# The opening of a one-layer hybrid diffusion block: when the modulation loads begin, and where x's second 512 tokens stand among the weight loads

## Chip, cores and metric

The kernel runs on the eight cores of one Trainium2 chip. Each core works on its own 1536 tokens (two prompts of 256 tokens and one latent grid of 1024) with all of the weights. The metric is the device time of the slowest core in microseconds.

## What is computed

One layer of an adaLN-modulated backbone: a half-step SwiGLU FFN, a mixer (gated linear attention heads and Mamba-2 heads), a second half-step FFN, and a final norm. The change touches the start of the first FFN:

```python
mod = silu(c) @ w_mod + b_mod                 # 9 x 1024 columns; shift, scale, gate for three sublayers
sh1, sc1, g1, sh2, sc2, g2, sh3, sc3, g3 = split(mod, 9)
h = rmsnorm(x, norm_ffn1) * (1 + sc1) + sh1
g, u = split(h @ ffn1_w_in, 2)                # 1024 -> 2 x 2816
x = x + 0.5 * g1 * ((silu(g) * u) @ ffn1_w_out)
h = rmsnorm(x, norm_mix) * (1 + sc2) + sh2
...
```

## The kernel before

**Tiling.** x lies transposed in SBUF (`xT`, 8 feature tiles k of 128 by 1536 tokens, float32), its normed and modulated form in `hT` (bfloat16). Tokens go in three tiles t of 512; t = 0 are the prompts, t = 1 and 2 the latent grid. `ffn1_w_in` comes in 11 blocks b, each with the columns of two g tiles and two u tiles (jj = 0, 1); in this text block b = 0 is weight block one, b = 1 block two, b = 2 block three. `w_mod` comes in 18 blocks; the first four (modulation blocks 0 to 3) hold the shift and scale of the first norm.

**Five instruction streams by hand.** Each engine has its own program (`pe_prog` for TensorE, `act_prog` for ScalarE, `dve_prog` for VectorE, `pool_prog` for GpSimd, `sp_prog` for the sync queue), in a fixed order; engines wait for each other by semaphores. `at(name, ...)` gives the semaphore and the count to wait for, `inc` and `dma` raise it (a DMA by 16). GpSimd issues all weight loads (float32 in HBM, bfloat16 in SBUF). They go into four slots in rotation (`slots.take`): a load waits until the last reader of the block that had its slot before is done. So modulation blocks 0 to 3 take slots 0 to 3, weight blocks one to three take slots 0 to 2 and wait for the matmuls of modulation blocks 0 to 2, `f_mod`. The sync queue loads x, the constants (`consts`, 704 KB) and four small one-row tables (`rows`).

**The opening.** The sync queue issues the two halves of x's first 512 tokens (`x_tile(0)`, feature tiles 0 to 3 and 4 to 7), then consts, then the four rows. GpSimd waits for consts and for both halves, and issues the four modulation loads. It then waits for `bcT` (the row tables spread over all partitions), issues four small loads, and weight block one. When weight block one has landed, the sync queue issues x's second 512 tokens; GpSimd issues blocks two and three behind these, and when block three has landed the sync queue issues x's third 512 tokens, for which GpSimd waits before modulation block 4.

**TensorE's order.** It spreads the row tables (L1033, one tile of 256 columns, one of 80), sums the squares of t = 0 over the features (`norm_sums(0, 0)`, 8 matmuls at L591), does the modulation blocks 0 to 3 (L573, 32 matmuls each with 2 columns), and then `ffn(0)`. Its order is `FF_IN[0]`: for t = 0, 1, 2 the six tiles of blocks b = 0, 1, 2, then the other blocks with all t. A tile (b, jj, t) is 16 matmuls of 128 x 512 at L606, eight for g and eight for u. `norm_sums(0, 1)` stands behind the third tile (n = 2), `norm_sums(0, 2)` behind the ninth; tile n = 6 is the first of t = 1 and needs `hT` of t = 1.

**ScalarE's and VectorE's order.** ScalarE squares x of t = 1 (L1074, 8 instructions) ahead of the Silu of tile n = 1 (L1110), and does the rstd of t = 1 (L1078, L1080) and the modulated `hT` (L1085, 8) ahead of the Silu of tile n = 3. VectorE multiplies Silu by u (L1386) and scales x by rstd (L1373, 8) behind tile n = 2. The squares of all eight feature tiles wait for both halves of x.

Of the kernel before, what the change touches and what calls it, by code (L numbers as in the profile page):

```python
# [25 lines left out]
class Signals:  # L26
# [18 lines left out]
    def inc(self, name, *key):  # L45
        return self._up(1, name, key)

    def dma(self, name, *key):
        return self._up(16, name, key)

    def at(self, name, *key):
        value = self.table[(name,) + key] if self.table else 1
        return self._sem(name), value
# [50 lines left out]
def view(sb, off, nelem, dt):  # L104
    a = sb[:, off // 4:(off + nelem * _esize(dt)) // 4]
    return a if dt == F32 else a.bitcast(dt)
# [25 lines left out]
def program(table):  # L132
# [38 lines left out]
    with contextlib.ExitStack() as es:  # L171
# [3 lines left out]
        at, inc, dma = sig.at, sig.inc, sig.dma  # L175
# [78 lines left out]
        slots = Slots(table.get("slots", {}))  # L254
# [810 lines left out]
        def act_prog(e):  # L1065
            def norm_squares(i, t, sq, ks=range(8)):
                if t > 0:
                    e.wait_ge(*at("f_ss", i, t - 1))
                for k in ks:
                    if i == 0:  # L1070
                        e.wait_ge(*at("x%d" % t, 1))
                    elif i > 0:
                        e.wait_ge(*at("xres", *last_xres(i, k, t)))
                    e.activation(sq[:, k], xT[:, k, t * 512:(t + 1) * 512], AF.Square).then_inc(*inc("sq", i, t, k))  # L1074
# [14 lines left out]
            def norm_mod(i, t):  # L1089
                norm_squares(i, t, sq8)  # L1090
                norm_rstd(i, t)
                norm_apply(i, t)

            def ffn(i):
                if i == 2:
                    e.wait_ge(*at("hT", 2, 1, 7))
                for n, (b, jj, t) in enumerate(FF_IN[i]):
                    if i == 0 and n in (1, 7):
                        norm_squares(0, 1 if n == 1 else 2, sq8)
                    if i == 0 and n in (3, 9):  # L1100
                        norm_rstd(0, 1 if n == 3 else 2)
                        norm_apply(0, 1 if n == 3 else 2)
                    if i == 2 and n == 4:
                        norm_rstd(2, 2)
                        norm_apply(2, 2)
                        e.wait_ge(*at("hT", i, 2, 7))
                    e.wait_ge(*at("f_g", i, b, jj, t))
                    if n >= 3:
                        e.wait_ge(*at("actT", i, *FF_IN[i][n - 3]))
                    e.activation(tmp[n % 3], banks.of("g", i, b, jj, t), AF.Silu).then_inc(*inc("sgt", i, b, jj, t))  # L1110
# [159 lines left out]
            e.wait_ge(*at("rt", 1))  # L1270
            e.activation(scT, cols[:, 72:88], AF.Silu).then_inc(*inc("scT"))
            norm_squares(0, 0, sq8)
            norm_rstd(0, 0)
            e.wait_ge(*at("bcT", 1))
# [537 lines left out]
        def pool_prog(e):  # L1812
            def load(key, src, until):
                i, waits = slots.take(key, until)
                for w in waits:
                    e.wait_ge(*w)
                e.dma_start(out=view(sb, slot_off[i], src.shape[1], BF16), in_=src).then_inc(*dma("slot%d" % i, key))  # L1817

            def mod(hb):
                load(("mod", hb), w_mod[hb], ("f_mod", hb))  # L1820

            def ffn(i):
                wi, wo = f_in[i], f_out[i]
                for b in range(11):
                    if (i, b) == (0, 1):
                        e.wait_ge(*at("x1", 1))
                    load(("in", i, b), wi[b], ("f_u", i, b, 1, 2))
                    if (i, b) == (0, 2):
                        e.wait_ge(*at("x2", 1))
                    for hb in mod_after_in(i, b):  # L1830
                        mod(hb)
                for m in range(8):
                    load(("out", i, m), wo[m], ("f_o", i, m, 2))
                    if mod_after_out(i, m):
                        mod(mod_after_out(i, m))

            def ssd(M, g):
                w, NCK = M.w, M.NCK

                def weighted_x(i):  # L1840
                    for si, d, c, on in M.steps(i):
                        if on:
                            if i > 0:
                                e.wait_ge(*at("f_rec", w, g, si, d, i - 1))
                            e.tensor_tensor(v3(M.T_xw[si][d]), v3(M.x_tok[:, c, :]), bc3(M.SM[:, d, 2, c, :]), ALU.mult) \  # L1845
                                .then_inc(*inc("xw", w, g, si, d, i))

                e.wait_ge(*at("wdt", w, g, 1))
                e.wait_ge(*at("xtok0", w, g, NCK - 2))
                e.wait_ge(*at("xtok1", w, g, NCK - 1))  # L1850
                e.wait_ge(*at("btok", w, g, NCK // 4 - 1))
                for i in range(M.nstep):
                    weighted_x(i)

            def wout(M, part):
                for blk in range(2):
                    load(("wo", M.w, part, blk), w_out[part // 2 + blk],
                         ("f_o", 1, M.w, part, (blk + 1) * 4 - 1, M.NTL - 1))

            def gate_weight(M, h):  # L1860
                for c4 in range(M.NCK // 4):
                    e.wait_ge(*at("rs", M.w, h, M.last_value(range(c4 * 4, c4 * 4 + 4))))
                    r4 = M.rs[h % 2][:, c4 * 4:c4 * 4 + 4, :]
                    ins = e.tensor_tensor(r4, r4, gnw_bc.unsqueeze(1).to_broadcast([128, 4, 256]), ALU.mult)  # L1864
                ins.then_inc(*inc("rsw", M.w, h))

            e.wait_ge(*at("consts"))
            e.wait_ge(*at("x0", 1))
            for hb in range(4):
                mod(hb)  # L1870
            e.wait_ge(*at("bcT", 1))
            e.wait_ge(*at("bcT", 0))
            for d in range(2):
                e.dma_start(out=wa2[32 * d:32 * d + 16, :], in_=w_a2[d]).then_inc(*dma("wa2", 2 * d))
                e.dma_start(out=wa2[32 * d + 16:32 * d + 17, :], in_=b_a[d:d + 1, :]).then_inc(*dma("wa2", 2 * d + 1))
            ffn(0)
            for M in MIX:
                w, NCK, NTL = M.w, M.NCK, M.NTL
                load(("lr", w), w_lr[0], ("f_dtp", w))
                def ssd_loads(g):  # L1880
                    load(("X", w, g), w_x[g], ("f_xc", w, g, 3, NTL - 1))
                    load(("BC", w, g), w_bc[g], ("f_xc", w, g, 5, NTL - 1))

                def gla_loads(h):
                    load(("A", w, h), w_a[h], ("f_k", w, h, NTL - 1))
                    load(("B", w, h), w_b[h], ("f_vr", w, h, M.vr_order[-1]))

                gla_loads(0)
                gla_loads(1)
                for h in range(4):  # L1890
                    gate_weight(M, h)
                    if h < 2:
                        gla_loads(h + 2)
                    elif h == 2:
                        ssd_loads(0)
                    else:
                        wout(M, 0)
                for g in range(2):
                    if g == 1:
                        ssd_loads(1)  # L1900
                    load(("Z", w, g), w_z[g], ("f_bz", w, g, NCK - 1))
                ssd(M, 0)
                wout(M, 4)
                if M.is2d:
                    slots.take(("yt0", w), ("f_o", 1, w, 4, 7, 0))
                ssd(M, 1)
            ffn(2)


        def sp_prog(e):  # L1910
            def x_tile(t):
                for half in range(2):
                    e.dma_start(out=xT[:, 4 * half:4 * half + 4, t * 512:(t + 1) * 512],
                                in_=xin[t, :, 2048 * half:2048 * half + 2048].rearrange("p (k n) -> p k n", k=4)) \
                        .then_inc(*dma("x%d" % t, half))

            e.dma_start(out=cols, in_=rt[:, 0:240]).then_inc(*dma("rt", 0))
            e.dma_start(out=snwT, in_=rt[:, 240:248]).then_inc(*dma("rt", 1))
# [1 line left out]
            e.dma_start(out=cst, in_=consts_d).then_inc(*dma("consts"))  # L1920
            for n, (lo, src) in enumerate(((0, gnw), (256, dsk), (272, dtb), (304, alog))):
                e.dma_start(out=rowtab[0:1, lo:lo + src.shape[1]], in_=src).then_inc(*dma("rows", n))
            e.wait_ge(*slots.landed(("in", 0, 0)))
            x_tile(1)
            e.wait_ge(*slots.landed(("in", 0, 2)))
            x_tile(2)
# [41 lines left out]
        with nc.Block() as block:  # L1968
            block.tensor(pe_prog)
            block.scalar(act_prog)  # L1970
            block.vector(dve_prog)
            block.gpsimd(pool_prog)
            block.sync(sp_prog)
# [96 lines left out]
```

## Time and profile before

| | |
|---|---|
| median of 3 runs | 1487.61 us (1487.42 to 1487.76) |
| profiled execution, its own time | 1488.83 us |
| its span on the slowest core (7) | 1487.2 us |
| spans of the eight cores | 1476.9 to 1487.2 us |
| TensorE busy, on core 7 | 1327.9 us (89%) |
| ScalarE / VectorE / GpSimd busy | 626.4 / 603.4 / 131.6 us |
| loads of w_mod, ffn_w_in and x | 1024 KB in SBUF each (x: per half) |

The profile is of one execution, and its rows are of core 7 if no other is named. Times are from the start of the span. In the rows, PE is TensorE, PEld its weight loads, ACT ScalarE, DVE VectorE, POOL GpSimd, and an engine name with a q behind it (SPq, POOLq) is its queue as issuer of DMAs. "ns" stands only where it is said, else numbers are microseconds. A line such as `16.04 9.86 DMA SB<-w_mod` in the chain means that the end of the kernel hung for 9.86 us from 16.04 on this transfer, from its issue to its landing.

### The profile page before, as it was taken

What the parts mean: (1) busy time and instruction counts of PE and PEld (TensorE: products, weight loads), DVE (VectorE), ACT (ScalarE), POOL (GpSimd) and SP (SyncE); (2) the same over time, 40 slices, a digit from 0 to 9 for tenths busy, and PEclk for the clock granted to TensorE, in tenths of its full rate; (3) what the DMA queues carried; (4) which work ended last, traced back from release to release, by engine and by line L of the source; (5) the groups of instructions that cost most, each with busy time, mean ns of one, the idle gap of its engine ahead of it and who ended that gap; (6) DMA issues with size and microseconds to landing.
All of it is one profiled execution on the core that took longest, in us unless ns stands there. A gap on an engine that the chain in (4) does not pass through costs nothing.

```text
span 1487.2 us, 25256 instructions; the slowest of 8 cores (1476.9 to 1487.2 us)
## 1 busy us (share of the span) xinstructions
PE 1327.9 (89%) x8780; PEld 680.2 (46%) x8780; DVE 603.4 (41%) x1134; ACT 626.4 (42%) x1470; POOL 131.6 (9%) x158
## 2 busy tenths in 40 slices
PE   1399999999989888779888899898799999999998
PEld 1144444444434445444444445554554444444445
DVE  2032221111247736556666443855865222211124
ACT  2362111100367637725677516866758211110014
POOL 1000000000001112201011102204000000000000
PEclk8599999999999999989899899999999999999999
DMA  7836447555154673221222232110104333212213
GB/s 157 168 95 113 86 86 142 102 99 95 32 89 80 125 137 71 62 48 32 51 50 51 58 72 72 30 30 1 30 2 85 58 57 57 48 27 51 41 48 142
DMA packets 24451, 107.11 MB, mean 72 GB/s; under 512 B 2663, under 2 KB 6152, under 8 KB 16136
## 3 DMA queue, kind: packets, MB, share of 16 engines
q0 software_dynamic: 13664, 85.24, 31.6%
q1 hardware_dynamic: 10664, 20.25, 3.9%
q8 instruction: 75, 1.23, 0.3%
q14 instruction: 48, 0.39, 0.1%
HBM read 180.23 MB, written 10.49 MB: 128 GB/s over the span
## 4 chain that ended last, share of the span: by engine, by line
PE 71%; ACT 9%; issue 7%; DVE 6%; DMA 4%; POOL 2%; DVEq 0%; ACTq 0%; SPq 0%; POOLq 0%
PE PS L573 34%; PE PS L606 29%; ACT SB L1215 3%; DMA SB<-ffn_w_in 2%; PE PS L827 2%; POOL SB L1845 2%; DVE SB L1678 1%; DMA SB<-consts 1%; PE PS L591 1%; DMA SB<-w_mod 1%; PE PS L661 1%; DVE SB L1373 1%; DMA SB<-xin 1%; ACT SB L1074 1%; ACT L1120 1%
## 5 line engine op out<-in xcount | busy, mean ns | idle before, releaser
L573 PE MATMUL PS<-SB 128*128 128x512 bf16 (+5 forms) x3770 | 627.2, 321 | 49.7 <-DMA SB<-w_mod 22.9
L606 PE MATMUL PS<-SB 128*128 128x512 bf16 x2112 | 463.8, 382 | 14.9 <-DMA SB<-ffn_w_in 10.6
L573 PEld LDWEIGHTS PS<-SB 128*128 128x128 bf16 x3770 | 301.5, 99 | 346.7 <-issue 79.9
L606 PEld LDWEIGHTS PS<-SB 128*128 128x128 bf16 x2112 | 207.3, 98 | 266.5 <-issue 23.2
L1386 DVE TENSOR_TENSOR SB<-SB,PS 128x512 bf16<-128x512 f32 x132 | 89.9, 687 | 366.1 <-PE PS L606 337.5
L1110 ACT ACTIVATE SB<-PS 128x512 f32<-128x512 f32 x132 | 77.8, 597 | 336.2 <-PE PS L606 336.2
L1379 DVE SCALAR_TENSOR_TENSOR SB<-PS,SB 128x512 f32<-128x512 f32 x95 | 71.0, 750 | 201.6 <-PE PS L573 201.4
L1215 ACT ACTIVATE SB<-PS,SB 128x128 f32<-128x128 f32 x384 | 108.0, 380 | 15.9 <-DVE SB L1678 8.4
L1678 DVE TENSOR_TENSOR SB<-SB 128x512 bf16<-128x512 f32 x96 | 71.0, 742 | 28.0 <-ACT SB L1215 28.0
L1074 ACT ACTIVATE SB<-SB 128x512 bf16<-128x512 f32 x72 | 39.4, 616 | 95.8 <-DVE SB L1379 83.4
L1085 ACT ACTIVATE SB<-SB 128x512 bf16<-128x512 f32 x72 | 51.7, 801 | 33.3 <-DVE SB L1359 24.8
L1845 POOL TENSOR_TENSOR SB<-SB 128x512 bf16<-128x512 bf16 x44 | 54.0, 1255 | 95.3 <-DVE SB L1601 62.5
L1373 DVE TENSOR_TENSOR SB<-SB 128x512 f32<-128x512 f32 x72 | 45.8, 687 | 28.0 <-ACT SB L1080 27.7
L1321 ACT ACTIVATE SB<-PS 128x512 bf16<-128x512 f32 x24 | 14.3, 596 | 99.1 <-PE PS L661 99.1
L895 PE MATMUL PS<-SB 128*128 128x128 bf16 x384 | 54.3, 222 | 0.0
L897 PE MATMUL PS<-SB 128*128 128x128 bf16 x384 | 54.3, 222 | 0.0
L1817 POOL DMA_DIRECT2D SB<-ffn_w_in x22 | 11.7, 533 | 388.5 <-PE PS L606 267.7
L897 PEld LDWEIGHTS PS<-SB 128*128 128x128 bf16 x384 | 38.1, 99 | 12.0 <-issue 1.1
L1864 POOL TENSOR_TENSOR SB<-SB 128x1024 bf16<-128x1024 bf16 x12 | 25.5, 2134 | 202.4 <-ACT SB L1137 202.4
L955 PE MATMUL PS<-SB 128*128 128x64 bf16 x384 | 27.3, 194 | 16.6 <-DVE SB L1678 16.0
L892 PE MATMUL PS<-SB 128*128 128x512 bf16 x96 | 37.3, 388 | 3.7 <-ACT SB L1215 3.3
L1152 ACT ACTIVATE SB<-SB 128x256 bf16<-128x256 f32 x80 | 35.2, 499 | 11.3 <-DVE SB L1534 10.5
(170 smaller groups left out, 1105.0 us busy)
## 6 DMA issues: line engine op xcount, KB each, us to landing
SB<-ffn_w_in POOLq DMA_DIRECT2D x22, 1024.0 KB, 9.0
SB<-w_mod POOLq DMA_DIRECT2D x18, 1024.0 KB, 12.4
SB<-ffn_w_out POOLq DMA_DIRECT2D x16, 704.0 KB, 7.1
SB<-w_b POOLq DMA_DIRECT2D x8, 1024.0 KB, 9.2
SB<-w_out POOLq DMA_DIRECT2D x8, 1024.0 KB, 9.2
SB<-xin SPq DMA_DIRECT2D x6, 1024.0 KB, 8.1
y<-SB SPq DMA_DIRECT2D x12, 512.0 KB, 2.7
SB<-w_a POOLq DMA_DIRECT2D x8, 512.0 KB, 6.8
```

What stands on the lines that cost most here:

```text
L573: ins = e.matmul(out, lhsT, rhs, start=(i == 0), stop=(i == last))
L606: ins = e.matmul(bk, sv[:, k, c0:c0 + 128], hT[:, k, t * 512:(t + 1) * 512], start=(k == 0), stop=(k == 7))
L895: e.matmul(o_, M.dtah[:, c, c0 + h4:c0 + h4 + 1].to_broadcast([128, 128]), TRIb[d], start=False, stop=False)
L897: ins = e.matmul(o_, M.dtal[:, c, c0 + h4:c0 + h4 + 1].to_broadcast([128, 128]), TRIb[d], start=False, stop=(h4 == 3))
L1074: e.activation(sq[:, k], xT[:, k, t * 512:(t + 1) * 512], AF.Square).then_inc(*inc("sq", i, t, k))
L1110: e.activation(tmp[n % 3], banks.of("g", i, b, jj, t), AF.Silu).then_inc(*inc("sgt", i, b, jj, t))
L1215: ins = e.activation(M.T_eL[ui % 2][:, h4, :], banks.of("bb", w, g, u)[:, h4 * 128:(h4 + 1) * 128], AF.Exp, bias=M.SM[:, d, 0, c, hh:hh + 1])
L1373: e.tensor_tensor(tmp_of(i, n), xT[:, k, t * 512:(t + 1) * 512], rstd_of(i, t), ALU.mult) \
L1379: e.scalar_tensor_tensor(xs, banks.of("o", *key), gatT[:, i, m, v:v + 1], xs, ALU.mult, ALU.add) \
L1386: e.tensor_tensor(actT[:, 2 * b + jj, t * 512:(t + 1) * 512], tmp[n % 3], banks.of("u", i, b, jj, t), ALU.mult).then_inc(*inc("actT", i, b ...
L1678: e.tensor_tensor(M.T_scr[ui % 2], M.T_eL[ui % 2], M.CB[:, c, :].unsqueeze(1).to_broadcast([128, 4, 128]), ALU.mult).then_inc(*inc("scr", ...
L1845: e.tensor_tensor(v3(M.T_xw[si][d]), v3(M.x_tok[:, c, :]), bc3(M.SM[:, d, 2, c, :]), ALU.mult) \
```

## The change

Four edits. The two halves of each x tile get semaphores of their own (`xa0`, `xb0`, ...). GpSimd's first modulation load waits for the first half of x's first tokens alone, and no longer for consts and the second half. GpSimd no longer waits for x's second tokens ahead of weight block two. And the sync queue issues x's second tokens when weight block two has landed, where it was weight block one. ScalarE's squares still wait for both halves.

```diff
@@ act_prog, norm_squares
                     if i == 0:
-                        e.wait_ge(*at("x%d" % t, 1))
+                        e.wait_ge(*at("xa%d" % t))
+                        e.wait_ge(*at("xb%d" % t))
@@ pool_prog, ffn
                 for b in range(11):
-                    if (i, b) == (0, 1):
-                        e.wait_ge(*at("x1", 1))
                     load(("in", i, b), wi[b], ("f_u", i, b, 1, 2))
                     if (i, b) == (0, 2):
-                        e.wait_ge(*at("x2", 1))
+                        e.wait_ge(*at("xa2"))
+                        e.wait_ge(*at("xb2"))
@@ pool_prog
-            e.wait_ge(*at("consts"))
-            e.wait_ge(*at("x0", 1))
+            e.wait_ge(*at("xa0"))
             for hb in range(4):
                 mod(hb)
@@ sp_prog, x_tile
-                        .then_inc(*dma("x%d" % t, half))
+                        .then_inc(*dma(("xa%d", "xb%d")[half] % t))
@@ sp_prog
-            e.wait_ge(*slots.landed(("in", 0, 0)))
+            e.wait_ge(*slots.landed(("in", 0, 1)))
             x_tile(1)
```

GpSimd's queue at the start of the program, before. `w_mod` are the modulation blocks, `gla_w_a` and `gla_b_a` the four small loads, the three `ffn_w_in` are weight blocks one to three; `s_x1` is raised by x's second tokens:

```order
L1817 DMA SB<-w_mod 128x4096 [waits s_consts,s_x0]
L1817 DMA SB<-w_mod 128x4096 x3
L1874 DMA SB<-gla_w_a 16x512 [waits s_bcT]
L1875 DMA SB<-gla_b_a 1x16x32
L1874 DMA SB<-gla_w_a 16x512
L1875 DMA SB<-gla_b_a 1x16x32
L1817 DMA SB<-ffn_w_in 128x4096 [waits s_f_mod]
L1817 DMA SB<-ffn_w_in 128x4096 [waits s_x1,s_f_mod]
L1817 DMA SB<-ffn_w_in 128x4096 [waits s_f_mod]
L1817 DMA SB<-w_mod 128x4096 [waits s_x2,s_f_mod]
```

The same stretch after the change:

```order
L1818 DMA SB<-w_mod 128x4096 [waits s_xa0]
L1818 DMA SB<-w_mod 128x4096 x3
L1873 DMA SB<-gla_w_a 16x512 [waits s_bcT]
L1874 DMA SB<-gla_b_a 1x16x32
L1873 DMA SB<-gla_w_a 16x512
L1874 DMA SB<-gla_b_a 1x16x32
L1818 DMA SB<-ffn_w_in 128x4096 [waits s_f_mod] x3
L1818 DMA SB<-w_mod 128x4096 [waits s_xa2,s_xb2,s_f_mod]
```

No instruction has changed its place; two waits for transfers of the sync queue are gone, and three weight blocks now wait for the modulation blocks alone.

The sync queue's first DMAs before; slot 0 is raised by weight block one, slot 2 by block three:

```order
L1913 DMA SB<-xin 128x4x512 x2
L1920 DMA SB<-consts 128x1408
L1922 DMA SB<-gla_norm_w 1x256
L1922 DMA SB<-d_skip 1x16
L1922 DMA SB<-dt_bias 1x32
L1922 DMA SB<-a_log 1x32
L1913 DMA SB<-xin 128x4x512 [waits s_slot0]
L1913 DMA SB<-xin 128x4x512
L1913 DMA SB<-xin 128x4x512 [waits s_slot2]
```

and after:

```order
L1912 DMA SB<-xin 128x4x512 x2
L1919 DMA SB<-consts 128x1408
L1921 DMA SB<-gla_norm_w 1x256
L1921 DMA SB<-d_skip 1x16
L1921 DMA SB<-dt_bias 1x32
L1921 DMA SB<-a_log 1x32
L1912 DMA SB<-xin 128x4x512 [waits s_slot1]
L1912 DMA SB<-xin 128x4x512
L1912 DMA SB<-xin 128x4x512 [waits s_slot2]
```

The order is the same here too; x's second tokens now wait for slot 1, weight block two.

## Rows read from the trace of the kernel before

**Rows 1.** The page: busy time (share, instructions); chain by engine; issues by tile.

```profile
PE 1327.9 (89%) x8780; PEld 680.2 (46%) x8780; DVE 603.4 (41%) x1134; ACT 626.4 (42%) x1470; POOL 131.6 (9%) x158
...
PE 71%; ACT 9%; issue 7%; DVE 6%; DMA 4%; POOL 2%; DVEq 0%; ACTq 0%; SPq 0%; POOLq 0%
...
SB<-w_mod POOLq DMA_DIRECT2D x18, 1024.0 KB, 12.4
```

**Rows 2.** Chain that ended last, in order of time: start, duration, what.

```profile
1.96 0.42 SPq L1913
...
2.98 12.38 DMA SB<-consts
...
16.04 9.86 DMA SB<-w_mod
...
27.58 24.29 DMA SB<-ffn_w_in
...
52.38 8.98 DMA SB<-xin
...
61.98 10.37 DMA SB<-ffn_w_in
...
72.58 6.46 PE PS L606 x16
...
80.77 20.72 PE PS L606 x96
```

**Rows 3.** Spans and granted clock of three cores.

```profile
core 1: 1479.0 us, clock 0.977
...
core 6: 1477.7 us, clock 0.968
core 7: 1487.2 us, clock 0.961
```

**Rows 4.** Timeline of core 6: start, duration, what [idle before, releaser].

```profile
58.39 1.06 POOL L1817 DMA_DIRECT2D SB<-ffn_w_in  x2 [32.17 <-DMA SB<-xin]
...
66.21 6.41 PE L606 MATMUL PS<-SB 128*128 128x512 bf16 x16 [6.68 <-DMA SB<-ffn_w_in]
```

**Rows 5.** DMA issues of 0:2.4 and 2.4:2.9, the halves: us to landing last.

```profile
SB<-xin SPq DMA_DIRECT2D x1, 1024.0 KB, 7.6
...
SB<-xin SPq DMA_DIRECT2D x1, 1024.0 KB, 11.3
```

**Rows 6.** DMA packets of all queues from 16.0 to 18.2.

```profile
DMA packets 0, 0.00 MB, mean 0 GB/s; under 512 B 0, under 2 KB 0, under 8 KB 0
```

**Rows 7.** DMA by queue, 12.5 to 16.0: packets, MB, share (q1: sync queue).

```profile
q1 hardware_dynamic: 137, 0.58, 41.9%
```

**Rows 8.** DMA by queue, 468 to 470 (q0: GpSimd's loads; q1: state stores).

```profile
q0 software_dynamic: 46, 0.38, 100.0%
q1 hardware_dynamic: 46, 0.05, 8.5%
```

**Rows 9.** Timeline of core 7, opening; columns as in rows 4.

```profile
16.13 1.53 PE L1033 MATMUL PS<-SB 1*128 1x256 f32 x4 [16.13 <-DMA SB<-a_log]
...
17.60 3.24 PE L591 MATMUL PS<-SB 128*128 128x512 bf16 x8
...
46.74 0.99 PE L573 MATMUL PS<-SB 128*128 128x2 bf16 x32 [5.95 <-DMA SB<-w_mod]
...
52.12 9.90 PE L606 MATMUL PS<-SB 128*128 128x512 bf16 x32 [4.38 <-ACT SB L1085]
...
61.45 4.26 ACT L1074 ACTIVATE SB<-SB 128x512 bf16<-128x512 f32 x8 [3.79 <-DMA SB<-xin]
...
84.42 5.75 ACT L1085 ACTIVATE SB<-SB 128x512 bf16<-128x512 f32 x8 [0.96 <-DVE SB L1373]
...
93.52 4.25 ACT L1074 ACTIVATE SB<-SB 128x512 bf16<-128x512 f32 x8
```

**Rows 10.** Windows, core 7: busy by engine, then granted clock, DMA share, GB/s.

```profile
72.60:79.00 6.40, 6.40 (x17) 2.36 (x18) 0.00 (x0) 0.60 (x1) 0.00 (x0) 0.55 0.68 131
```

## Prediction, made before the changed kernel had run

> **What bounds the kernel now.** I read the views in this order: the page's busy shares and chain, the chain of the first 135 us in order of time, the spans of all cores, the timeline of the same stretch, and last the DMA packets by queue. TensorE is busy 1327.9 us and carries 71% of the chain [rows 1]: after the opening this kernel is TensorE work end to end, so whatever moves the opening moves the end by as much. The opening itself is no TensorE work. Its chain [rows 2] goes consts landing (2.98 + 12.38 = 15.36), four w_mod blocks issued from 16.04 (the first lands at 25.90), weight block one, landed at 27.58 + 24.29 = 51.87, then x's second 512 tokens (52.38 + 8.98 = 61.36), then weight block two (61.98 + 10.37 = 72.35). From 72.58 on TensorE has no gap: one tile (a pair of g and u, 16 matmuls), the sums of squares of the second tokens (norm_sums(0,1)), and from 80.77 96 matmuls without a break. So the chain is one of transfers issued one behind the other, with the DMA engines empty between them, and the mark to watch is the end of norm_sums(0,1), 80.77.
>
> The cores do not agree [rows 3]: 7 ends at 1487.2, 1 and 6 at 1479.0 and 1477.7. Core 6 issues weight block two at 58.39 and not at 61.98, and has it at 66.2 and not at 72.35 [rows 2, 4]; most of the distance arises in the very stretch that the change touches. The slow cores set the time, and they have the most to win.
>
> **The change, part by part.**
>
> (a) *w_mod loads wait for the first half of x's first tokens alone.* That half lands 7.6 us behind its issue at 1.96, at about 9.5 [rows 2, 5]; consts landed at 15.36. GpSimd took 0.7 us from there to its first issue (16.04), so that issue moves to 10.2, by 5.8 us. Not all of it is gained, since what is still to come on the sync queue then shares the DMA engines. The first bytes of a load come about 2.3 us after its issue (until 18.2 no packet moved, [rows 6]), so at 12.5, and at that time 0.58 MB of x, consts and small rows are left [rows 7]; at 2.1 MB in 8.98 - 2.3 = 6.7 us, the rate of x's second tokens, that is 1.9, say 2.0 us. Net: 3.8 us.
>
> What stood behind the wait that is gone: consts and the small rows, now in competition. One queue's small packets and the other's 8 KB packets (0.38 MB in 46) go one for one, 46 against 46 in 2 us [rows 8]. 137 small ones are left at 12.5 [rows 7], 8.6 per DMA engine. A block of 1024 KB [rows 1] is 8 large ones per engine in 6.5 us (below), so a turn costs 0.8 us, and some 0.25 for the small packet: 8.6 turns are 9 us, and the engine that carries the four one-row loads may need 17 turns, 18 us. The rows then land between 22 and 31 instead of 16. Behind them TensorE does the row broadcast (1.5 us), norm_sums(0,0) (3.2) and the first modulation block (1.0) [rows 9], and GpSimd issues weight block one 0.6 us later, at 28 to 37. It is needed in the queue 2.3 us before the fourth w_mod block is through, at 39.3, so this costs nothing, with a cover of 2 us in the worse case. The first tokens' norm is covered too: the fourth w_mod block was used at 46.74 [rows 9] and will be at about 42.
>
> The Trainium skill (DMA: Bandwidth & Descriptors, section Queues, rings and completion order) says that a DMA engine drains a whole packet of typically some 9 to 17 descriptors from one ring before it turns to the next. By that rule consts' eight pieces per engine would go in one turn, the small rows would be there by about 17, and the rival on starvation below would have no chance. The trace has as many packets of one queue as of the other within 2 us, which fits single turns better, so I keep that rival.
>
> (b) *Weight blocks two and three no longer wait for x's second tokens.* Their slots come free with modulation blocks 1 and 2, long before block one lands, so all seven loads stand in the queue without a gap. The rate when all cores stream: w_mod block one landed at 25.90, weight block one at 51.87, four blocks later, 6.49 us each [rows 2]. The first takes 9.86 us from its issue. Sum for block three: 10.2 + 9.86 + 2.0 + 6 x 6.49 = 61.0; block two at 54.5, block one at 48.0 (51.87 before).
>
> (c) *x's second tokens are issued when block two has landed*, at 54.5 instead of 51.94. Their first bytes come at about 57 and share with block three, whose large packets take most of the engines; the rest follows alone. All that is queued must be through by 61.0 + 6.7 = 67.7; with the second half of x's first tokens as the dear end (11.3 us from issue [rows 5], less 2.3) at 70.0; if x takes a larger share earlier, at 66. I take 68.2, near the first, since the dear end includes the start of the program. Third tokens: issued at 61.0, landed by 76; their squares began at 93.52 before [rows 9], so there is nothing there.
>
> (d) *What TensorE does.* First tiles from 48.3 for 9.9 us, as before [rows 9], to 58.2; then the third tile, which no longer waits for block two, to about 62. Then norm_sums(0,1), which stands ahead of the fourth tile, waits for the squares. They begin at 68.3 and take 4.26 us [rows 9], its last matmul follows 0.25 us later: 72.8. So a 10 us wait for block two turns into a 7 us wait for x. Against 80.77 that is **8.0 us** earlier.
>
> (e) *What is late next.* Two small terms. Behind the wait of before the granted clock was 0.55, mostly the lower level of 1.2 GHz [rows 10], and one tile took 6.46 us where a tile of the next 96 matmuls takes 20.72 / 6 = 3.45 [rows 2]: 3 us of loss that 80.77 includes. After the change a tile comes only behind norm_sums(0,1), whose eight matmuls go at the pace of ScalarE (0.53 us) and may be paid at the lower clock for free. The tiles after it lose between 0 and 3 us; I take 1.5. And from norm_sums(0,1) to the last hT of the second tokens it was 84.42 + 5.75 - 80.77 = 9.4 us [rows 2, 9], against 10.4 for the three tiles that cover it; two Silus of 0.6 us now stand ahead of it, as they wait behind the late squares: 10.6, so 0 to 0.3 us. Sum: 8.0 - 1.5 - 0.3 = **6.2 us**.
>
> From there all is as before, 1487.2 - 80.8 = 1406 us of TensorE-bound work. The profiled execution took 1488.83 us with a span of 1487.2; the median of the runs is 1487.61. Forecast: 1487.6 - 6.2 = **1481.4 us**. The fast cores win little (core 1 ends at 1479.0), so a gain over about 8 us would not show in full.
>
> **The rivals.**
>
> *x comes in earlier.* It takes half of the bytes beside block three and lands near 65.5; norm_sums(0,1) ends near 70. The cores that are fast today then set the end, at about 1478.5. For it: the first bytes are due 4 us before block three is through. Against it: one 8 KB packet for each small one [rows 8]. Chance 0.12.
>
> *The stream is slower than 6.5 us per block.* All cores now pull without a pause. Core 7's block two took 10.37 us from its issue where core 6's took 7.8 [rows 2, 4], so a block can cost 2.5 us more. If the six blocks behind the first take 7.4 us each, x lands 5.5 us later and the gain is 0.7: within 0.2%, 1486.9. Chance 0.17.
>
> *The small rows starve.* TensorE takes the modulation blocks only behind the row broadcast. Every microsecond that the rows land after 33 (39.3 less 6.3 for TensorE and GpSimd) opens a hole in the queue and moves blocks one to three and x with it; from 39 the kernel is slower than before, from 42 measurably. The last needs over 28 turns on one engine: if the first bytes of w_mod came with half of x's 32 pieces per engine outstanding, 16 + 17 = 33 turns, 35 us, rows at 47: 8 us slower, 1495.6. Against it: 12.5 is where the second half is all but through [rows 7]. Chance 0.08.
>
> *It doesn't do what it says*, that is, TensorE still waits for a weight block behind x: excluded by the order of GpSimd's instructions, in which no wait for x stands ahead of the three blocks any more.
>
> **How the numbers follow.** The likeliest case (0.63) has 1479 to 1484.5. A measurement of this kernel can tell about 0.2% (3.0 us) from no change. Faster by more than that: 0.63 + 0.12 = 0.75; within: 0.17; slower: 0.08. The range takes in the first rival and most of the second: 1478.0 to 1486.5.
>
> **What would show it.** In the profile after: the first w_mod issue at about 10.2 (a); consts landing after 16 and before 25, small rows before 33 (a); blocks one, two, three landing near 48, 54.5, 61 (b); the wait of TensorE for block two gone, and in its place norm_sums(0,1) waiting for ScalarE's squares, these for x, until about 68 (c, d); end of norm_sums(0,1) near 73 (d); the tile behind it at 3.5 to 6.5 us (e); the slow cores nearer to the fast ones. I am wrong if blocks take over 7.2 us each, if the rows land after 33, or if x lands after 72.

## The result, and the profile after

The changed kernel takes 1481.28 us (median), the kernel before 1487.78 us beside it; the ratio is 0.9954, with a 95% interval of 0.9942 to 0.9966. The forecast was 1481.4 us. Some executions of both kernels were disturbed over a whole die (1587 to 1600 us); all ratios here are made without such executions, and where a median contains them the ratio is the number to read.

First the page of the kernel after, to be laid beside [rows 1]: span and busy time.

```profile
span 1479.5 us, 25279 instructions; the slowest of 8 cores (1474.7 to 1479.5 us)
...
PE 1329.4 (90%) x8780; PEld 681.1 (46%) x8780; DVE 603.5 (41%) x1134; ACT 626.4 (42%) x1470; POOL 131.6 (9%) x158
```

TensorE does the same work (1329.4 against 1327.9 us busy) in a span that is 7.7 us shorter. It is idle time that has gone. The spans of the cores, in which the slowest is now core 1, not core 7:

```profile
core 1: 1479.5 us, clock 0.972
...
core 7: 1476.6 us, clock 0.968
```

Core 7 won 10.6 us, core 1 lost 0.5 [rows 3]. That is not a matter of these two cores. In the profiled execution of before, one core of each pair (0 and 1, 2 and 3, 4 and 5, 6 and 7) is late: cores 0, 2, 5 and 7 end at 1483.7 to 1487.2 us, the others at 1476.9 to 1479.0. So it is in all 38 executions of the kernel before that count in the ratios of the experiments: the two cores of a pair differ by 2.9 to 9.3 us, 6.3 in the mean, and which of them is late changes. In the changed kernel's eight such executions (these and the ones run again below) they differ by at most 4.1 us. So the change takes the late core of each pair down to the early one, and the early ones win little. What makes one core of a pair late is not shown by any run.

The chain that ended last, on core 1, in order of time (start, duration, what), is what answers to [rows 2]:

```profile
1.98 7.65 DMA SB<-xin
...
10.90 17.18 DMA SB<-w_mod
...
29.78 23.58 DMA SB<-ffn_w_in
...
53.87 11.97 DMA SB<-xin
...
66.69 4.14 PE PS L591 x8
70.84 21.87 PE PS L606 x96
```

Consts have left the chain, and so has the weight block that stood behind x. It goes from the first half of x by w_mod and weight block two (landed 29.78 + 23.58 = 53.36) to x's second tokens (53.87 + 11.97 = 65.84) and by norm_sums(0,1) to 70.84, where it was 80.77. The timeline of core 1 gives the rest; an entry in brackets is the idle time ahead and who ended it:

```profile
10.24 2.25 POOL L1818 DMA_DIRECT2D SB<-w_mod  x4 [9.54 <-DMA SB<-xin]
...
16.35 1.54 PE L1033 MATMUL PS<-SB 1*128 1x256 f32 x4 [16.35 <-DMA SB<-a_log]
...
22.45 0.99 PE L573 MATMUL PS<-SB 128*128 128x2 bf16 x32 [1.04 <-DMA SB<-w_mod]
...
46.93 12.46 PE L606 MATMUL PS<-SB 128*128 128x512 bf16 x48 [5.70 <-DMA SB<-ffn_w_in]
...
65.92 4.27 ACT L1075 ACTIVATE SB<-SB 128x512 bf16<-128x512 f32 x8 [13.26 <-DMA SB<-xin]
66.69 4.14 PE L591 MATMUL PS<-SB 128*128 128x512 bf16 x8 [7.30 <-ACT SB L1075]
...
92.55 1.89 PE L591 MATMUL PS<-SB 128*128 128x512 bf16 x8
```

Three tiles (48 matmuls) now run in one piece from 46.93 to 59.4; then TensorE waits 7.30 us for ScalarE's squares, which wait for x. The windows of core 1 (busy time of PE, PEld, DVE, ACT, POOL, then granted clock, DMA share, GB/s) show the same three stretches:

```profile
59.40:66.70 7.30, 0.01 (x1) 0.04 (x1) 0.00 (x0) 0.78 (x2) 0.00 (x0) 0.75 1.04 352
66.70:70.70 4.00, 4.00 (x9) 0.94 (x10) 0.00 (x0) 4.00 (x9) 0.00 (x0) 0.51 0.84 290
70.70:92.70 22.00, 22.00 (x98) 9.75 (x97) 9.45 (x15) 17.39 (x27) 0.53 (x1) 0.94 0.29 49
```

While TensorE is idle the DMA engines are full (share 1.04). That speaks for a wait for bytes and not for a late issue; the run with x free, below, tests it. The norm sums run at 0.51, nearly all at 1.2 GHz, and the 96 matmuls behind them take 21.87 instead of 20.72 us.

Last, the queues from 12.5 to 16.0, where [rows 7] had 137 packets of the sync queue alone:

```profile
q0 software_dynamic: 43, 0.35, 58.6%
q1 hardware_dynamic: 149, 0.63, 48.8%
```

The sync queue has moved its rest (149 packets) in this stretch although w_mod packets now come beside it. But most of it went ahead of them. The last two microseconds, 14 to 15 and 15 to 16:

```profile
q0 software_dynamic: 18, 0.15, 83.0%
q1 hardware_dynamic: 25, 0.08, 24.5%
...
q0 software_dynamic: 22, 0.18, 106.6%
q1 hardware_dynamic: 9, 0.00, 0.9%
```

From 12.5 to 14.0 it was 115 packets of the sync queue beside 3 of w_mod, from there 34 beside 40. The row tables land at 16.35 (16.13 before), not between 22 and 31 as forecast.

### The profile page after: what moved, and what is told of

It is laid out like the page before. It is cut to its first block, busy times and chain, and to the rows that moved or that the text cites. A ratio compares the mean times of both kernels' runs of the same rounds, so it can differ in the third digit from the quotient of the medians.

```text
span 1479.5 us, 25279 instructions; the slowest of 8 cores (1474.7 to 1479.5 us)
## 1 busy us (share of the span) xinstructions
PE 1329.4 (90%) x8780; PEld 681.1 (46%) x8780; DVE 603.5 (41%) x1134; ACT 626.4 (42%) x1470; POOL 131.6 (9%) x158
## 4 chain that ended last, share of the span: by engine, by line
PE 72%; ACT 9%; issue 6%; DVE 6%; DMA 4%; POOL 2%; DVEq 0%; ACTq 0%; SPq 0%; POOLq 0%
PE PS L573 35%; PE PS L606 30%; ACT SB L1216 3%; PE PS L827 2%; POOL SB L1845 2%; DMA SB<-ffn_w_in 2%; DMA SB<-xin 1%; DMA SB<-w_mod 1%; DVE SB L1679 1%; PE PS L591 1%; PE PS L661 1%; DVE SB L1374 1%; DVE SB L1645 1%; ACT L1121 1%; ACT SB L1153 1%
## 6 DMA issues: line engine op xcount, KB each, us to landing
SB<-w_out POOLq DMA_DIRECT2D x8, 1024.0 KB, 10.2
```

## The experiments

All are edits of the changed kernel, and ratios are to the kernel before on the same chip.

**One half alone.** The change has two parts; each was run without the other.

> Half of the change: the modulation loads begin behind the first half of x's first tokens, but the order is the old one (weight block one, x's second tokens, blocks two and three). Theory (two gains that add up, each from DMA engines that no longer stand empty): first modulation issue near 10, block one landed near 47, x's second tokens near 56.5, block two near 66, and the end of norm_sums(0,1) 4 to 5 us ahead of the kernel before (80.8 on its slow core), time 1483 to 1484. Rival (the early start is given back, since the rest of the opening is one transfer behind the other and the cores only collide more): less than 1.5 us, 1486 to 1488.

```diff
                 for b in range(11):
+                    if (i, b) == (0, 1):
+                        e.wait_ge(*at("xa1"))
+                        e.wait_ge(*at("xb1"))
                     load(("in", i, b), wi[b], ("f_u", i, b, 1, 2))
...
-            e.wait_ge(*slots.landed(("in", 0, 1)))
+            e.wait_ge(*slots.landed(("in", 0, 0)))
             x_tile(1)
```

Measured: ratio 0.9981 (0.9971 to 0.9991), 1486.19 us. The chain of its slowest core:

```profile
48.64 10.26 DMA SB<-xin
...
59.51 11.19 DMA SB<-ffn_w_in
...
78.75 20.72 PE PS L606 x96
```

Block one landed at 48.1, 3.7 us ahead of before. But the x transfer then took 10.26 us, not 8.98, and block two 11.19, not 10.37 [rows 2], so, with a third tile 0.4 us shorter, only 2.0 of the 3.7 us are left at the end of norm_sums(0,1) (78.75 against 80.77). My theory of 4 to 5 us was too high, and the time lies where the rival had it, although by ratio it is a gain of 2.8 us and not of less than 1.5. A head start in a chain of single transfers is partly given back.

> The other half: weight blocks two and three ahead of x's second tokens, but the modulation loads wait for consts and both halves of x's first tokens as before. Theory: first modulation issue at 16, block one near 52, block two near 58.5, x's second tokens near 70.5, end of norm_sums(0,1) near 75.5, time 1482.5 to 1484.5. Together with the other half it must give the 6.5 us of the whole change, up to a cap where cores other than today's slow ones set the end. Rival (the reorder alone is the whole gain): 1481.5 or less.

```diff
+            e.wait_ge(*at("consts"))
             e.wait_ge(*at("xa0"))
+            e.wait_ge(*at("xb0"))
             for hb in range(4):
                 mod(hb)
```

Measured: ratio 0.9979 (0.9970 to 0.9989), 1485.83 us. The chain of its slowest core:

```profile
35.30 23.85 DMA SB<-ffn_w_in
...
59.67 11.92 DMA SB<-xin
...
76.66 10.27 PE PS L606 x44
```

Block two landed at 59.15, x at 71.6, and norm_sums(0,1) ended at 76.66, one microsecond behind the expectation. The time is above the expected 1482.5 to 1484.5 too, and the rival, for which this half is the whole gain, is out. The halves give 2.8 and 3.1 us, 5.9 together, the whole 6.8 (0.46% of 1488): they add up within their intervals, and neither is the whole gain.

**The small packets beside large ones.** Here the modulation loads wait for nothing, so that all of x's first tokens, consts and the rows run beside them.

> The changed kernel with no wait at all ahead of the modulation loads, so that they run beside all of x's first tokens, consts and the small rows. It prices the rival on starvation. Theory (one large packet of GpSimd's queue for each small one of the sync queue): the 41 turns and more that x, consts and rows need per DMA engine last until the modulation blocks are all through, near 36; the rows land near 40, TensorE's first modulation block comes near 47, block one lands near 57, end of norm_sums(0,1) near 80, time near 1490. Rival (the two queues share by bytes, or the sync queue, being first, goes through unhindered): rows by 25, block one near 45, end of norm_sums(0,1) below 70, time 1480 or less.

```diff
-            e.wait_ge(*at("xa0"))
             for hb in range(4):
                 mod(hb)
```

Measured: ratio 1.0021 (1.0011 to 1.0031), 1492.38 us, slower than the kernel before although its loads start 14.5 us sooner. The packets by queue from 14 to 34 us, and then the chain, both on its slowest core:

```profile
q0 software_dynamic: 388, 2.90, 87.0%
q1 hardware_dynamic: 386, 0.77, 14.1%
```

```profile
41.68 1.53 PE PS L1033 x4
...
46.74 0.85 PE PS L573 x32
...
48.99 16.25 DMA SB<-ffn_w_in
65.75 13.14 DMA SB<-xin
79.75 4.22 PE PS L591 x8
```

388 packets against 386 in 20 us: one for one, and since the one kind has 8 KB and the other 2 KB, the sync queue gets a fifth of the bytes. The row broadcast starts at 41.68, released by consts and not by the rows, the first modulation block comes at 46.74, and weight blocks can be issued only then. So the starvation that was a rival of the forecast is real when the large loads are there first; the expected chain (rows near 40, modulation near 47, norm_sums(0,1) to 80) is off by 1.7 us for the row broadcast and by 4 for the sums.

**How the landing of x sets the end.** The changed kernel was run again beside three others.

> The changed kernel as it is, on the same chip as the next three, to compare them with. Both theories expect the ratio of the first measurement, 0.9954 within 0.0015, and on the slowest core the end of norm_sums(0,1) near 71.

Measured: ratio 0.9950 (0.9931 to 0.9970), 1481.3 us. ScalarE's squares on core 7, as the base of the next three (on this core and on the slowest, 4, x has landed at 67.4, 1.6 us later than in the first measurement, and the time is the same):

```profile
67.42 4.26 ACT L1075 ACTIVATE SB<-SB 128x512 bf16<-128x512 f32 x8 [13.29 <-DMA SB<-xin]
...
72.21 21.60 PE L606 MATMUL PS<-SB 128*128 128x512 bf16 x96
```

> The changed kernel with x's second tokens issued one block later still, when block three has landed. In the changed kernel x's first bytes came at 57.7, just as block three ended at 59, so issuing it with block two's landing buys hardly more than the latency. Theory (the landing of x sets the end of the opening, microsecond for microsecond): x lands 3 to 4 us later, near 69.5, end of norm_sums(0,1) near 74.5, time 3 to 4 us above the changed kernel. Rival (x's landing is covered by the blocks): no change within 1 us.

```diff
-            e.wait_ge(*slots.landed(("in", 0, 1)))
+            e.wait_ge(*slots.landed(("in", 0, 2)))
             x_tile(1)
```

Measured: ratio 0.9978 (0.9967 to 0.9988), 1485.72 us, 4.4 us above the changed kernel. Its slowest core, 6:

```profile
72.45 4.26 ACT L1075 ACTIVATE SB<-SB 128x512 bf16<-128x512 f32 x8 [18.42 <-DMA SB<-xin]
...
77.24 18.06 PE L606 MATMUL PS<-SB 128*128 128x512 bf16 x82
```

x lands 5.0 us later, the tile behind norm_sums(0,1) starts 5.0 us later, and the time is 4.4 us longer: nearly one for one, and both more than the 3 to 4 us expected. x's landing is the end of the opening.

> The changed kernel with x's second tokens issued when block one has landed, and block three not held back. Theory (small packets get one turn for each large one, as in the run with no wait): beside blocks two and three x gets about 12 of its 66 turns per DMA engine in 12 us and the rest alone behind them, so that it lands near 64 to 65, 1 to 2 us ahead of the changed kernel; end of norm_sums(0,1) near 69.5, time 1 to 2 us below the changed kernel. Rival (x takes its share by bytes, or the gain of the earlier run came from the earlier issue and not from holding block three back): x lands near 61, end of norm_sums(0,1) near 65.5, time as in the run with x between the blocks, 6 to 8 us below the changed kernel.

```diff
-            e.wait_ge(*slots.landed(("in", 0, 1)))
+            e.wait_ge(*slots.landed(("in", 0, 0)))
             x_tile(1)
```

Measured: ratio 0.9953 (0.9937 to 0.9969), 1481.85 us: no gain at all. On its slowest core (7) the chain shows x for 18.94 us, and the queues from 54 to 58 us show why:

```profile
48.76 18.94 DMA SB<-xin
```

```profile
q0 software_dynamic: 78, 0.61, 88.7%
q1 hardware_dynamic: 79, 0.16, 13.7%
```

x is issued 5 us sooner and lands at 67.7, as in the changed kernel. Each of its packets costs a weight block a turn, and it lands when all that was issued ahead of x's third tokens is through. The rival is out, and my own 1 to 2 us was too much as well: an earlier issue into full DMA engines buys nothing.

**Is it TensorE's order?**

> The changed kernel with norm_sums(0,1) one tile later in TensorE's order, behind the fourth tile, which fills part of TensorE's wait for x. Theory (behind x's landing it is the chain of squares, sums, rstd, scaling and hT that sets the seventh tile, some 15 us, not TensorE's work): TensorE's wait gets 3.5 us shorter and comes back ahead of the seventh tile; the tile behind starts within 1 us of before, time within 1 us of the changed kernel. Rival (TensorE's work behind norm_sums(0,1) is the path, and the idle clock with it): 3 us or more gained.

```diff
-                    if i == 0 and n in (2, 8):
-                        norm_sums(0, 1 if n == 2 else 2, sq8)
+                    if i == 0 and n in (3, 8):
+                        norm_sums(0, 1 if n == 3 else 2, sq8)
```

Measured: ratio 0.9943 (0.9921 to 0.9966), 1480.42 us, 0.9 below the changed kernel. The intervals of the two ratios overlap, but the executions beside each other do not (1480.13 to 1481.02 against 1481.22 to 1481.34 us), so a gain of just under 1 us is likely, within what was expected. Core 7, its slowest:

```profile
48.51 16.34 PE L606 MATMUL PS<-SB 128*128 128x512 bf16 x64 [4.93 <-DMA SB<-ffn_w_in]
...
73.23 7.36 PE L606 MATMUL PS<-SB 128*128 128x512 bf16 x32
...
77.25 5.75 ACT L1086 ACTIVATE SB<-SB 128x512 bf16<-128x512 f32 x8 [0.96 <-DVE SB L1374]
...
83.25 11.99 PE L606 MATMUL PS<-SB 128*128 128x512 bf16 x47 [2.67 <-ACT SB L1086]
```

Four tiles run ahead of the wait and two behind it, and then TensorE waits 2.67 us for hT of the second tokens: the filled gap comes back in another place, as expected. The path behind x is squares, sums, rstd, scaling, hT (67.4 or 68.4 to 83), and three tiles of TensorE just cover it: the second measurement of the changed kernel has no wait there (96 matmuls in one piece from 72.21), two tiles leave 2.67 us.

**Taking a block from in front of x.** If x lands when all that was issued ahead of it is through, block three must be held back.

> The changed kernel, but x's second tokens are issued when block one has landed, beside block two, and GpSimd issues block three only when the first half of them has landed. Theory (the end of the opening hangs on the landing of x's second tokens, plus 5 us of squares and sums, and not on block three): x lands near 60 instead of 66, end of norm_sums(0,1) near 65.5 instead of 70.8, block three lands near 67 in time for the fifth tile, time 4 to 5 us under the changed kernel, 1476 to 1477.5. Rival (TensorE's third tile or fifth tile becomes the late one, because block two or three lands later): the end of norm_sums(0,1) stays within 2 us of 70.8 or TensorE waits for a weight block behind it, time 1479.5 or more.

```diff
                 for b in range(11):
+                    if (i, b) == (0, 2):
+                        e.wait_ge(*at("xa1"))
                     load(("in", i, b), wi[b], ("f_u", i, b, 1, 2))
...
-            e.wait_ge(*slots.landed(("in", 0, 1)))
+            e.wait_ge(*slots.landed(("in", 0, 0)))
             x_tile(1)
```

Measured: 1473.46 us, ratio 0.9895 (0.9880 to 0.9909). Its slowest core, 7:

```profile
60.88 4.26 ACT L1075 ACTIVATE SB<-SB 128x512 bf16<-128x512 f32 x8 [6.50 <-DMA SB<-xin]
61.65 4.01 PE L591 MATMUL PS<-SB 128*128 128x512 bf16 x8 [0.57 <-ACT SB L1075]
65.50 3.62 PE L606 MATMUL PS<-SB 128*128 128x512 bf16 x16
...
69.69 17.43 PE L606 MATMUL PS<-SB 128*128 128x512 bf16 x80 [0.57 <-DMA SB<-ffn_w_in]
```

x lands at 60.8, norm_sums(0,1) ends at 65.5 as expected, TensorE waits 0.57 us for x and 0.57 us for block three, and the gap is closed from both sides. The time is 2.5 to 4 us better than I had expected. The two profiled executions, slowest core against slowest core, are 7.5 us apart (1479.5 and 1472.0). 5.2 of them are there at the end of norm_sums(0,1). The 96 matmuls behind it give only 0.4: the first tile takes 3.62 us, but with the wait for block three it is 21.6 us in all, against 22.0. The other 1.9 us come behind norm_sums(0,2) (1385.1 us to the end, against 1387.0), where no edit was made, and no run says why. All cores end within 2.5 us of each other (1469.5 to 1472.0). This is the kernel that beats both. Run again beside two others:

> The kernel with x's second tokens beside block two and block three held back, unchanged, as the base of the next two on this chip. Expected: ratio to the kernel before 0.9895 within 0.002, end of norm_sums(0,1) on the slowest core near 65.5.

Measured: 1473.59 us, ratio 0.9897 (0.9881 to 0.9913); the slowest core's norm_sums(0,1) ended at 65.95, near the 65.5 expected.

> As the base, but x's second tokens are issued when the fourth modulation block has landed, one block sooner (beside block one and two). Theory (the DMA engines have no gap up to the landing of x in the base either, so x lands when all that was issued before it is through, whenever it is issued): x lands within 1 us of the base, near 60.5, and block one lands about 1 us later, as x takes some of its turns; time within 1.5 us of the base, 1473 to 1475. Rival (the issue of x is what makes it late): x lands 4 to 6 us sooner and the kernel gains 2 us or more.

```diff
-            e.wait_ge(*slots.landed(("in", 0, 0)))
+            e.wait_ge(*slots.landed(("mod", 3)))
             x_tile(1)
```

Measured: 1474.02 us, ratio 0.9901 (0.9883 to 0.9918), the same. Its slowest core, 1, in chain and timeline:

```profile
41.23 19.22 DMA SB<-xin
```

```profile
60.53 4.27 ACT L1075 ACTIVATE SB<-SB 128x512 bf16<-128x512 f32 x8 [5.65 <-DMA SB<-xin]
```

Issued 8 us sooner than in its base (41.23 against 49.19 in the base's chain), x lands less than 1 us sooner. Block one, expected 1 us later, is used at 49.04 on this core, where it was 48.92. This holds what the run with x free had taught.

> As the run one block sooner, but block two is held back too, until the first half of x's second tokens has landed: the old order, blocks one, x, two, three, without the gaps. Theory (the late one is whatever comes last in the queue of those that TensorE needs first): x lands near 55 to 56, but block two, which the third tile needs near 59, lands near 62, so that TensorE waits for it; the end of norm_sums(0,1) comes near 67.5 to 69, time 2 to 3.5 us above the base, 1475.5 to 1477. Rival (only the landing of x counts): end of norm_sums(0,1) near 62, 3 us below the base.

```diff
-                    if (i, b) == (0, 2):
+                    if (i, b) == (0, 1):
                         e.wait_ge(*at("xa1"))
                     load(("in", i, b), wi[b], ("f_u", i, b, 1, 2))
...
-            e.wait_ge(*slots.landed(("in", 0, 0)))
+            e.wait_ge(*slots.landed(("mod", 3)))
             x_tile(1)
```

Measured: ratio 0.9933 (0.9911 to 0.9954), from two executions, 1478.46 and 1479.36 us. Chain of its slowest core, 4:

```profile
42.08 9.38 DMA SB<-xin
...
52.07 11.86 DMA SB<-ffn_w_in
...
64.17 5.43 PE PS L606 x16
...
71.33 8.85 PE PS L606 x41
```

x has landed by 54, and it does not help: the third tile waits for block two until 64.17, and the tile behind norm_sums(0,1) starts at 71.33. Not x as such is the late one, but the last in line of what TensorE needs first. The direction was as expected, the size (5 us above the base) larger than the 2 to 3.5, since block two took 11.86 us from its issue.

## Why the forecast held, and where its steps did not

The time was met within 0.2 us, but not by every term. Point by point:

- **(a) Start of the modulation loads: held in its sum, failed in one step.** Issue at 10.24 (forecast 10.2), the first block used at 22.45 (22.1). What failed is "the rows then land between 22 and 31": they were there at 16.35. The step took it that w_mod's packets come from 12.5 on, when 137 small ones are left. On core 1 they came only after 13.5, 3.3 us behind the issue and not 2.3 (in the kernel before, too, there was none before 18.6, 2.6 us behind 16.04), and at 14.0 only 34 small ones were left: two turns per DMA engine, not 8.6. The turn of a small packet, put at 0.25 us without a row for it, was 0.12 us in the run with no wait (14.1% of 16 engines for 20 us, by 386), that of a large one 0.72 and not 0.8. All this cost nothing, and the rival on starvation did not occur; the run with no wait shows that its mechanism and its price (slower than before, row broadcast at 41.7) are real when the large loads come first.
- **The rule of whole packets.** By the Trainium skill (DMA: Bandwidth & Descriptors, section Queues, rings and completion order), a DMA engine drains a packet of many descriptors from one ring before it turns to the next, and from that I had "the small rows would be there by about 17". The trace shows 16.35, but for the reason given under (a). Where both queues had a backlog they moved 388 and 386 packets in 20 us, and the small transfers did starve, against what I had drawn from the rule. Equal counts do not say how many go in one turn, and no run here shows that; for this kernel the measured ratio decides.
- **(b) The stream without gaps: held.** Blocks one and two at 46.9 and 53.4 (forecast 48.0 and 54.5). From the first w_mod block's use to block two it is (53.36 - 22.45) / 5 = 6.2 us per block, not 6.49; on core 4 of the second measurement it is (54.36 - 21.95) / 5 = 6.5. The rival of a slower stream, 7.4 us per block, did not occur.
- **(c) x's landing: mis-sized.** 65.84 instead of 68.2, 2.4 us sooner. The time of landing is that of the first rival, but its mechanism, x taking half of the bytes, is refuted by the run with x free. Block three landed at about 60.1, where the sync queue issued the third tokens' x, 0.9 us sooner than the 61.0 forecast; the other 1.5 us is x's own rest behind block three, 5.7 us where the forecast had 7.2. In the second measurement (core 4) block three landed at about 61.9 and x at 67.4, 0.8 sooner than forecast, with a rest of 5.5 us.
- **(d) The wait moves from block two to x: held.** 7.30 us (forecast 7), ended by ScalarE's squares. norm_sums(0,1) ended at 70.84 instead of 72.8, so the gain up to here was 9.9 us, not 8.0; in the second measurement, slowest core, it was 8.3 (72.48).
- **(e) The small terms.** The lower clock cost 21.87 - 20.72 = 1.2 us (forecast 1.5), and the chain of rstd and hT nothing visible (0.3). norm_sums(0,2) starts at 92.55, where it was 101.32: 8.8 us gained on the slowest core against the 6.2 forecast.
- **"From there all is as before", and 1487.6 less the gain: here the errors hid each other.** From norm_sums(0,2) to the end it was 1487.2 - 101.32 = 1385.9 us on core 7 before; after, it is 1479.5 - 92.55 = 1387.0 on core 1. Another core is slowest now, and its rest is 1.1 us longer. The second step that failed is that the forecast took the gain from the profiled execution and subtracted it from the median: that execution (1488.83) was 1.05 above the median of 1487.78, that of after (1481.19) was not. 8.8 - 1.1 - 1.05 = 6.65, against 6.5 measured. In the second measurement norm_sums(0,2) starts at 93.84 on the slowest core, 7.5 us sooner than before, and the rest is 1479.8 - 93.84 = 1386.0, as before; 7.5 - 0.1 - 1.05 = 6.35. So "as before" missed once and held once, while the microsecond between the profiled execution and the median is in both. That an opening better than forecast by 1.3 to 2.6 us met these terms is luck, and 0.2 us is not the precision of the sum. That the fast cores would win little was said and is what happened.

What is not settled: why the rest of the kernel differs from core to core by up to 4 us (1382.9 on core 4 of the run after, whose norm_sums(0,2) starts at 93.78, to 1387.0 on core 1; before, it was 1382.7 to 1385.9); why one core of each pair was late before; and why the run with x between the blocks gained 1.9 us in the rest of the kernel. None of these was tried by itself.

## What to carry to other kernels

When the head of a kernel is a row of transfers, first close the gaps between them, then sort what is in the row by when it is needed; issuing a transfer sooner into DMA engines that are already full gave 0 us twice here, while holding one block back behind it gave nearly 8. Before a wait ahead of large loads is taken away, look for the small transfers that would run beside them, and keep the large ones behind the landing of the first. And price a gain on the slowest core only up to the next slowest one, and from more than one execution: between the two profiled executions the four late cores won 9.0 to 10.9 us, the four early ones 1.8 at most, and the kernel 6.5.

## What the runs showed of the hardware that I had not expected

- Two queues that both have a backlog went one packet for one packet, whatever the sizes: 388 (8 KB) against 386 (2 KB) in 20 us with no wait, 78 against 79 in 4 us with x free, 40 against 34 in the last 2 us of the small transfers in the changed kernel. So what the small packets lose hangs on how many are left when the large ones come: with 34 left the row broadcast started 0.2 us later than before (16.35), with x, consts and rows all left 25.6 us later (41.68).
- In a chain of single transfers one core of each pair of cores (0 and 1, 2 and 3, and so on) ended 2.9 to 9.3 us behind the other, in all 38 executions. With the modulation loads early but the old chain kept they still differed by up to 8.3 us (5.1 in the mean), in the changed kernel by at most 4.1 (1.3 in the mean).
- With all engines full, the landing of a transfer hardly depends on its issue: x issued at 54.9 (core 4 of the changed kernel's second run; landed at 67.4), at 48.8 (landed at 67.7); with block three behind it, at 49.2 (landed at 61.3) and at 41.2 (landed at 60.5).
